# An encoder's expert layers: TensorE's loop unrolled, up weights queued earlier, nine products a row tile

## What was changed

TensorE's loop over twelve steps becomes straight code, with counts instead of registers in its waits. The product of a row tile has a new form: the three token strips take 512 columns in one product, the fourth strip takes two of 256 into the two halves of the same bank, and a last round has four of 256. The embedding's up weights get a place of their own (e_up) and are queued after chunk 183 of 192, ahead of the last eight down chunks and after the up chunks of the last expert; ScalarE splits them after it has emptied the banks. Gate weight chunks 1 and 2 now both follow the stream directly, and their splits are put between the first up products. A chunk that ends its matrix is given back when that matrix is finished, not one chunk later. Some tiles move to make room.

```diff
+UP_BEHIND = STREAM - 9
...
-    return 3 * (n // 4) + n % 4 + 1 if n % 4 < 3 else 3 * (n // 4 + 1) + 1
+    return 3 * (n // 4) + n % 4 + 1
...
+            mat, k, e = chunk_of_stream(n)
+            in_loop = not isinstance(q, int)
+            if k < 3:
+                eng.wait_ge(moe_wused[l], at(used_count(n), 9 * STEPS if in_loop else 0, q))
+            else:
+                b, _, _, final = psum.get(*((f"down{l}", ("y", 0, 1)) if mat == "y" else (f"end{l}", (mat, STEPS - 1, 1))), 0)
+                eng.wait_ge(bank_full[b], at(final - (EXPERTS - 1 - e), STEPS if in_loop else 0, q))
...
+        def high_of_up(act, l):
+
+            act.wait_ge(up_in[l], 16)
+            nc.scalar.copy(e_w[0][:, 0, :], e_up[:, :]).then_inc(part_h, 1)
...
                     load(n)
+                    if n == UP_BEHIND:
+                        sp.dma_start(e_up[:, :].rearrange("p (t f) -> p t f", t=2), block_of(ple_w_up[l], 0, 2, 0, D))\
+                            .then_inc(up_in[l], 16)
...
                     silu("end", j)
-                    if j == STEPS - 1:
-                        matmuls_done(act, f"end{l}", ("u", j, 1))
-                        high_of_chunk(act, f"ple{l}", 0, dst=e_w[0][:, 0, :])
                     output("end", j, 0, STEPS * LOOPS + j)
+                high_of_up(act, l)
...
-                            for r in range(3):
-                                out = low[:, r * WIDE:(r + 1) * WIDE] if r < 2 else high[:, 0:WIDE]
-                                for strip in range(4):
-                                    g, first = (strip, r * WIDE) if strip < 3 else (r, MOE_N)
-                                    last = nc.tensor.matmul(out[strip * Q:(strip + 1) * Q, :],
-                                                            lhs[:, kt, g * Q:(g + 1) * Q],
-                                                            w[:, t, first:first + WIDE],
-                                                            start=(kt == 0 and r != 1), stop=(kt == DT - 1 and r != 0))
-                                if kt == DT - 1 and r == 1:
-                                    last.then_inc(low_full, 1)
+                            for strip in range(3):
+                                nc.tensor.matmul(low[strip * Q:(strip + 1) * Q, :], lhs[:, kt, strip * Q:(strip + 1) * Q],
+                                                 w[:, t, 0:2 * WIDE], start=(kt == 0), stop=(kt == DT - 1))
+                            for g in range(2):
+                                last = nc.tensor.matmul(low[CAP:P, g * WIDE:(g + 1) * WIDE], lhs[:, kt, g * Q:(g + 1) * Q],
+                                                        w[:, t, MOE_N:D], start=(kt == 0 and g == 0),
+                                                        stop=(kt == DT - 1 and g == 1))
+                            if kt == DT - 1:
+                                last.then_inc(low_full, 1)
+                            for strip in range(4):
+                                g, first = (strip, 2 * WIDE) if strip < 3 else (2, MOE_N)
+                                last = nc.tensor.matmul(high[strip * Q:(strip + 1) * Q, 0:WIDE],
+                                                        lhs[:, kt, g * Q:(g + 1) * Q], w[:, t, first:first + WIDE],
+                                                        start=(kt == 0), stop=(kt == DT - 1))
...
-                with pe.Fori(0, LOOPS) as q:
+                for q in range(LOOPS):
                     for j in range(STEPS):
-                        step("moe", j, j, q)
+                        step("moe", j, STEPS * q + j, q)
```

More of the change, by code:

```diff
@@ L385, in build @@
         m_hid = put("m_hid", [P, MOE_N], 144)
[L386 to L389, removed]
+        m_y = put("m_y", [CAP, D], 147)
+        m_y2 = put("m_y2", [CAP, D], 168)
+        m_xt = [put(f"m_xt{k}", [P, DT, CAP], 172 + 3 * k) for k in range(STEPS)]
+        m_hidt = [put(f"m_hidt{k}", [P, DT, CAP], 159 + 3 * k) for k in range(STEPS)]
         m_at = [[put(f"m_at{l}{g}", [COPIES[g], GROUPS[g][1]], kb + 2 - 2 * g) for g in range(2)]
@@ L394, in build @@
         m_lg = [put(f"m_lg{l}", [P, TT, EXPERTS], kb) for l, kb in enumerate((191, 199))]
-        e_w = [put(f"e_w{c}", [P, 2, 2048], kb, F32R) for c, kb in enumerate((16, 74, 176, 16, 32))]
+        e_w = [put(f"e_w{c}", [P, 2, 2048], kb, F32R) for c, kb in enumerate((16, 50, 176, 16, 32))]
         e_pt = [put(f"e_pt{k}", [P, 2, TOK], 32 + 6 * k, F32R) for k in range(2)]
         e_p = put("e_p", [P, TT, PLE], 96)
-        e_us = put("e_us", [P, TT, D], 50)
+        e_us = put("e_us", [P, TT, D], 66)
+        e_up = put("e_up", [P, 2048], 182)
         e_sig = put("e_sig", [P, 2, HALF], 90)
@@ L513, in plan_chunks @@
         def plan_chunks(phase, kind, passes=1):
-            raw_loads.add(phase, [((c, k), buffer_of(phase, c)) for c, (n, _) in enumerate(chunks[kind]) for k in range(n)],
-                          passes)
+            raw_loads.add(phase, [((c, k), buffer_of(phase, c)) for c, (n, _) in enumerate(chunks[kind]) for k in range(n)
+                                  if kind != "ple" or c], passes)
             splits_n.add(phase, [((c, k), 0) for c in range(len(chunks[kind])) for k in range(pieces_of(phase))], passes)
@@ L567, in build @@
         moe_hidt_set = [sem(f"moe_hidt_set{l}") for l in range(2)]
+        up_in = [sem(f"up_in{l}") for l in range(2)]
         moe_wused = [sem(f"moe_wused{l}") for l in range(2)]
@@ L605, in chunk_used @@
         def chunk_used(eng, l, n, q=0):
-            eng.wait_ge(moe_wused[l], at(used_count(n), 27 if n < STREAM - 24 and not isinstance(q, int) else 0, q))
+            mat, k, e = chunk_of_stream(n)
[5 more added lines that the diff above has]
+                eng.wait_ge(bank_full[b], at(final - (EXPERTS - 1 - e), STEPS if in_loop else 0, q))
         def bank_before(eng, phase, key, i=0):
@@ L651, in piece, with low_of_up @@
             return slice(k * w, (k + 1) * w)
+        def high_of_up(act, l):
+            act.wait_ge(up_in[l], 16)
+            nc.scalar.copy(e_w[0][:, 0, :], e_up[:, :]).then_inc(part_h, 1)
+        def low_of_up(dve, l):
+            dve.wait_ge(part_h, splits_n.get(f"ple{l}", (0, 0), 0)[3])
+            nc.vector.tensor_tensor(e_w[0][:, 1, :], e_up[:, :], e_w[0][:, 0, :].bitcast(F32), ALU.subtract)\
+                .then_inc(part_l, 1)
         def high_of_chunk(act, phase, c, i=0, dst=None, pieces=None):
@@ L872, in moe_loads @@
                     load(n)
+                for n in range(RING, RING + 12):
+                    chunk_used(sp, l, n - RING)
+                    load(n)
                 with sp.Fori(0, LOOPS) as q:
-                    for n in range(RING, RING + 12 * STEPS):
+                    for n in range(RING + 12, RING + 12 + 12 * STEPS):
                         chunk_used(sp, l, n - RING, q)
                         load(n, q)
-                for n in range(RING + 12 * STEPS * LOOPS, STREAM):
+                for n in range(RING + 12 + 12 * STEPS * LOOPS, STREAM):
                     chunk_used(sp, l, n - RING)
                     load(n)
+                    if n == UP_BEHIND:
+                        sp.dma_start(e_up[:, :].rearrange("p (t f) -> p t f", t=2), block_of(ple_w_up[l], 0, 2, 0, D))\
+                            .then_inc(up_in[l], 16)
             def ple_loads(l, order):
                 w = ple_w_gate[l]
[L884 to L887, removed]
+                srcs = [None] + [block_of(w, 4 * k, 4, f * HALF, HALF) for f in range(2) for k in range(2)]
+                for c in (1, 2):
+                    chunk_used(sp, l, STREAM - STREAM % RING + c % 2)
                     chunk(f"ple{l}", c, srcs[c])
-                raw_free(sp, f"ple{l}", 0)
-                chunk(f"ple{l}", 2, srcs[2])
                 def residual(tiles):
@@ L1307, in gate @@
                     nc.scalar.activation(e_sig[:, k, :], b[:, :], ACT.Sigmoid).then_inc(done, 1)
-                for c in range(1, 3):
+                for c in (1, 2):
+                    up(2 * c - 2, 2 * c)
                     high_of_chunk(act, phase, c, dst=e_w[c][:, 0, :])
-                up(0, 6)
+                up(4, 6)
                 squares(n, 0)
@@ L1675, in strips, with hidden_ready @@
                             between()
[L1677 to L1681, removed]
+                def hidden_ready(n):
+                    pe.wait_ge(moe_hidt_set[l], n)
                 def step(phase, j, n, q=0):
-                    columns_ready_of(n + 1, q)
+                    pe.wait_ge(moe_xt_set[l], n + 1)
                     for mat in "gu":
                         strips(phase, j, mat, m_xt[(j + 1) % STEPS], q)
-                    hidden_ready(n + 1, q)
+                    hidden_ready(n + 1)
                     strips(phase, j, "y", m_hidt[j], q)
@@ L2291, in embedding_weights @@
             def embedding_weights(l):
-                low_of(l, 0)
+                low_of_up(dve, l)
                 for j in range(TT // 2):
```

## The program it belongs to

```python
def expert_choice_moe(h, router_w, w_gate, w_up, w_down):
    ...
    aff = jax.nn.softmax((xt @ router_w).astype(F32), axis=-1)
    gates, idx = lax.top_k(aff.T, cap)
    xe = xt[idx]
    hid = jax.nn.silu(jnp.einsum('ecd,edf->ecf', xe, w_gate)) * jnp.einsum('ecd,edf->ecf', xe, w_up)
    ye = jnp.einsum('ecf,efd->ecd', hid, w_down) * gates[..., None].astype(h.dtype)
    y = jnp.zeros((n_tok, D), h.dtype).at[idx.reshape(-1)].add(ye.reshape(-1, D))
    return y.reshape(B, S, D)

def per_layer_embedding(h, p_i, norm_g, w_up, w_gate):
    gate = jax.nn.sigmoid((rms_norm(h, norm_g) @ w_gate).astype(F32))
    return ((p_i @ w_up).astype(F32) * gate).astype(h.dtype)
```

## Where the time went without the edit

| | |
|---|---|
| time, median of 3 runs | 2407.64 us (2407.09 to 2409.8) |
| the profiled execution's own time | 2406.97 us |
| its span | 2405.3 us |
| TensorE busy / VectorE / ScalarE | 95% / 50% / 26% |
| strip products of the experts (L1667) on TensorE | 688.6 + 351.1 us |
| moved by DMA | 579.82 MB, mean 241 GB/s over the span |
| granted TensorE clock, mean | 0.981 |

### One profiled run, no edit

One profiled execution on the slowest core, in us unless ns is written; L12 is line 12 of the kernel. 1 busy time (PEld: TensorE's weight loads), 2 busy tenths in 40 slices (PEclk: granted clock), 3 DMA queues, 4 the chain that ended last, 5 costly groups with the idle time before them and its releaser, 6 DMA issues.

```text
span 2405.3 us, 59624 instructions
## 1 busy us (share of the span) xinstructions
PE 2278.0 (95%) x25574; PEld 1662.7 (69%) x25574; DVE 1202.1 (50%) x2645; ACT 622.1 (26%) x1081; POOL 194.9 (8%) x343
## 2 busy tenths in 40 slices
PE   9999999999999999999979999999999889899897
PEld 8888888888777555556548888887777445455466
DVE  7565565465754442344225677666643343344244
ACT  5233233232401010110044455444201100111052
POOL 1000000000100000000101100000100000000011
PEclk9999999999999999999989999999999999999999
DMA  7324334223599999999952533332699999999931
GB/s 253 122 92 128 110 110 129 72 91 96 209 364 390 400 393 392 395 398 398 378 178 63 128 101 98 98 101 80 210 368 392 398 394 396 391 401 396 354 129 44
DMA packets 160767, 579.82 MB, mean 241 GB/s; under 512 B 23184, under 2 KB 64656, under 8 KB 111248
## 3 DMA queue, kind: packets, MB, share of 16 engines
q1 hardware_dynamic: 145904, 530.55, 57.9%
q0 software_dynamic: 14624, 45.63, 7.4%
HBM read 547.82 MB, written 30.43 MB: 240 GB/s over the span
## 4 chain that ended last, share of the span: by engine, by line
PE 81%; DMA 8%; DVE 6%; issue 3%; ACT 2%; POOL 0%; SPq 0%; DVEq 0%; POOLq 0%; ACTq 0%
PE bank L1520 40%; PE bank L1667 34%; PE bank L1443 3%; DMA raw<-in_ple_w_up 3%; DMA wt<-in_exp_w_up 2%; DMA wt<-in_exp_w_down 1%; DVE m_xt L2241 1%; DVE m_hidt L2262 1%; PE bank L1836 1%; PE bank L1818 1%; PE bank L1450 1%; DVE d_parts L670 1%; DMA raw<-in_ple_w_gate 0%; DVE m_hidt L2268 0%; PE bank L1557 0%
## 5 line engine op out<-in xcount | busy, mean ns | idle before, releaser
L1667 PE MATMUL bank<-wt,m_xt 128*32 128x256 f32 x12288 | 688.6, 384 | 47.7 <-issue 43.7
L1667 PEld LDWEIGHTS bank<-wt,m_xt 128*32 128x32 f32 x12288 | 409.4, 111 | 320.2 <-issue 62.7
L1520 PE MATMUL bank<-d_parts,xt 128*128 128x512 f32 (+1 forms) x1872 | 381.4, 359 | 2.2 <-DVE d_parts L670 1.8
L1667 PE MATMUL bank<-wt,m_hidt 128*32 128x256 f32 x6144 | 351.1, 385 | 34.0 <-ACT m_y L1269 26.1
L1520 PEld LDWEIGHTS bank<-d_parts,xt 128*128 128x128 f32 x1872 | 312.6, 189 | 55.2 <-issue 3.0
L2256 DVE TENSOR_TENSOR m_hid<-m_silu,bank 128x512 f32<-128x512 f32 x64 | 32.6, 550 | 610.0 <-PE bank L1667 610.0
L1667 PEld LDWEIGHTS bank<-wt,m_hidt 128*32 128x32 f32 x6144 | 204.9, 112 | 172.4 <-issue 38.6
L1520 PE MATMUL bank<-xt,d_parts 128*128 128x512 f32 (+1 forms) x1488 | 278.2, 342 | 5.4 <-DVE d_parts L670 3.1
L670 DVE TENSOR_TENSOR d_parts<-raw,d_parts 128x512 fp32r<-128x512 f32 (+1 forms) x168 | 215.5, 1295 | 107.5 <-ACT d_parts L661 106.6
L1520 PEld LDWEIGHTS bank<-xt,d_parts 128*128 128x128 f32 x1488 | 229.7, 189 | 36.0 <-issue 6.6
L661 ACT CAST d_parts<-raw 128x512 fp32r<-128x512 f32 (+1 forms) x168 | 183.5, 1108 | 195.9 <-PE bank L1520 185.3
(11 more groups left out here) (201 smaller groups left out, 1905.4 us busy)
## 6 DMA issues: line engine op xcount, KB each, us to landing
wt<-in_exp_w_gate SPq DMA_DIRECT2D x128, 1024.0 KB, 30.1
wt<-in_exp_w_up SPq DMA_DIRECT2D x128, 1024.0 KB, 29.5
wt<-in_exp_w_down SPq DMA_DIRECT2D x128, 1024.0 KB, 30.2
raw<-in_ret_w_in SPq DMA_DIRECT2D x32, 1024.0 KB, 5.1
raw<-in_na_w_in SPq DMA_DIRECT2D x24, 1024.0 KB, 5.2
raw<-in_ret_w_in SPq DMA_DIRECT2D x32, 512.0 KB, 4.6
raw<-in_ret_w_out SPq DMA_DIRECT2D x16, 1024.0 KB, 5.1
raw<-in_ple_w_gate SPq DMA_DIRECT2D x8, 1024.0 KB, 7.9
```

The source lines that it names most:

```text
L1520: ins = nc.tensor.matmul(b[0:m, 0:rhs.shape[-1]], lhs, rhs, start=(first and j == 0 and wk == xk == 0), stop=(last and j == tiles - 1 and ...
L1667: last = nc.tensor.matmul(out[strip * Q:(strip + 1) * Q, :], lhs[:, kt, g * Q:(g + 1) * Q], w[:, t, first:first + WIDE], start=(kt == 0 an ...
```

## A guess before measuring

The prediction took the weight stream to bound the expert stages. Saving 16.5 and 15.7 us at the two tails, together 32, less 2 us for new small waits, gave about 2377 us, 2365 to 2396 in 8 of 10 cases.

## On the chip

Change in run time: -1.3%.

The changed kernel takes 2377.31 us (median of 3 runs, 2374.84 to 2382.06) and the kernel before 2407.64 us: a ratio of 0.9874, with a 95% interval of 0.9854 to 0.9895, so 30.3 us less. The span of the profiled execution went from 2405.3 to 2373.1 us, its mean granted clock from 0.981 to 0.994, the executed instructions from 59,624 to 50,364.

What follows compares the result with a forecast made beforehand.

Steps and rivals of the forecast that it cites:

- the stream's rate doesn't depend on TensorE: Expert stages of both layers: DMA share 1.02 at 396 GB/s with TensorE never stopping, 1.02 at 399 with it standing 3 us.
- the jumps and the three products saved: Expert stages: 43.7 us of loop jumps over both layers and some product overhead go, but return as waits for weights.
- the last down chunk lands when the up weights did: Tail of both expert stages: one chunk's work (2.7 us) follows, ends at 1224.0 and 2287.1, saving 16.5 and 15.7 us.
- TensorE's 520 us a layer: Expert stage: TensorE's time for its strip products in each layer, almost balanced with the weight stream.
- some overhead of 3 in 12 products: TensorE's products in the expert stages: this overhead goes with the change, but should not count in full; no size given.
- 18,432 strip products: TensorE's expert-stage work in both layers, taking 688.6 + 351.1 us, or 520 us a layer.
- 2.7 us a chunk: Expert stage: TensorE's time for each of a layer's 192 weight chunks.
- The strongest way to the other side: Fourth strip's two products don't overlap: 520 us become 563 a layer, TensorE sets the end, about 2424 us; slower 0.12.
- the stream has the last word: Expert stages of both layers: the full weight stream sets the end, so a faster TensorE waits for weights instead.

## Looking back

### Why the prediction was right in its time and wrong in a step

The forecast was 2377 us, from 2365 to 2396, faster with a chance of 0.82; measured were 2377.31 us.

**The main cause.** ScalarE stood at the last load of the stream, the embedding's up weights, with full banks behind it that TensorE needed. Emptying the banks ahead of the split, with that load still last in the kernel before, gave 18.0 of the 30.3 us; everything in the change but TensorE's loop and products gave 17.8. TensorE's wait for the banks fell from 15.7 and 10.4 us to 2.6 and 2.6 in both. The earlier place of the load in the stream brought nothing measurable beside that, with the loop and twelve products in place; beside the straight code and nine products it wasn't tested apart. The other 11.6 us (2388.87 to 2377.31) came with the straight code and the nine products. The Trainium skill (PSUM — Partial Sum Buffer, Engine vs sequencer instructions) says that ScalarE's queue is strictly first in, first out; the trace agrees: before, the emptying of the banks began at 1223.1 us, right behind the split at 1221.3, while the products that filled them had ended at 1210.3.

**That the stream's rate doesn't depend on TensorE, and that the jumps and the three products saved therefore get nothing in the sum.** This is the step that failed. The jumps' 43.8 us did mostly come back as waits for weights. But straight code and nine products alone made the kernel 8.1 us faster, and the up weights, last in the stream, landed 4.5 us (first layer) and 5.3 us (second) sooner. A DMA share of 1.02 had been read as a fixed rate; from 690 to 1150 us it is 1.02 in both kernels, while the queue that carries the weights moved 169.75 MB before and 171.07 MB with straight code and nine products. In the second layer the kernel before had no wait for weights at all: TensorE was behind the stream there, with 28.2 us of jumps.

**That the last down chunk lands when the up weights did, and one chunk's work follows: 32 us less.** The ends came out as forecast: 1224.1 us for 1224.0, and 2271.0 for 2270.6 (2287.1 less the 16.5 of the first layer). The way there was another. In the changed kernel the last weights waited for land at 1203.9 us, and the remaining 20 us are TensorE's and ScalarE's work. Two errors cancelled, and that is luck. With the loop and the twelve products put back, so that the up weights' part stands alone, the term measured 20.6 us over both stages, not 32: 2.6 us of each bubble stay, since ScalarE needs them to empty the banks, and in the second layer TensorE had only 10.4 us to win where 15.7 were forecast, since TensorE, not the stream, set the tail there. The last down chunk did land about when forecast (1220.6 us in the first layer), but the stage ended 6.8 us behind it and not 2.7. The straight code and the nine products, put at nothing, made up the rest.

**TensorE's 520 us a layer, with some overhead of 3 in 12 products.** At full clock a row tile costs the same in both forms. Before, 16 row tiles took 20.71 us (836.34 to 857.05), 1.294 us each; after, one takes 1.295 us (starts at 1150.60, 1151.90 and 1153.19 in the chain of waits). The 520 us held slow stretches: after a jump of 5.2 us the granted clock was 0.50 (the level of 1.2 GHz) in the next 4 us, and the 16 row tiles behind it took 22.8 us (803.21 to 825.98). The 18,432 strip products of the prediction are instructions, two a product; its 2.7 us a chunk stays the same.

**The strongest way to the other side, that the fourth strip's second product can't overlap and a row tile costs 13 units of 256 columns.** It didn't happen; the row tile costs 12, the same 1.295 us.

**That the stream has the last word** held for the changed kernel. With 32.5 MB a layer left out of its stream (half of nearly every down chunk), one run was 66.5 us faster, all waits for weights went, and each stage fell to 503.5 us, from 540.1 and 534.3.

### What to carry to other kernels

A load that comes last in a saturated stream is dangerous less for its bytes than for who waits for it: put that wait behind everything that another engine needs from the same queue, and look for it in the trace as a stop whose releaser had itself been idle, waiting for a DMA. Before crediting a faster engine, ask for each stage whether it or the stream is behind: the same kernel had one layer of each kind. And a forecast that hits the time can still rest on two terms that cancel; runs of each part alone show it.

### What the runs showed of the hardware that was not expected

At each jump of its loop TensorE stood for 4.8 to 5.3 us in the kernel before. In the second layer each jump had a second stop of 4.0 to 4.6 us three instructions later, wherever the loop body held twelve products a row tile; with nine there was one stop of 4.4 to 4.7 us. In the first layer there was one stop a jump with either. The granted clock fell with the stops: it was 0.50 through the 4 us behind a single stop (803 to 807 us), and with two stops still 0.50 from 1874 to 1882 us. The Trainium skill (Runtime: NRT & Kernel Launch, Instruction fetch mechanics) says that a taken branch out of the fetched window waits for the target page to be fetched by DMA; the stops of 5 us at the loop's head, which no engine released, agree with it. What the second stop waits for no run here tested.

The instruction fetch takes part in the full stream. In the DMA view of 690 to 1150 us (transfers, MB, share of 16 engines), the kernel before has

```profile
q8 instruction: 67, 1.10, 1.0%
```

and the changed kernel

```profile
q8 instruction: 47, 0.77, 0.7%
```

With the twelve products put back alone it is 63 transfers, 1.03 MB and 0.9%. The 0.3% are 1.4 us of that stretch, so fewer instructions would leave the weights some room. That is less than half of the 4.5 us by which the first layer's up weights landed sooner with straight code and nine products alone; where the rest comes from stays open.
